# Both ends of the expert stage: where the first and last gathered rows go, and in what order

## The chip, the cores and the metric

The kernel runs on one core of a Trainium2 chip. The metric is the device time of one execution in microseconds (us). The core has TensorE (PE), VectorE (DVE), ScalarE (ACT) and GpSimd (POOL), which work side by side and wait for each other through semaphores. Transfers between the chip's main memory and the on-chip memory are made by 16 DMA engines; here SyncE (SP) issues the weight loads and POOL issues the gathers of single rows by index.

## What is computed

Two transformer blocks over 256 tokens of width 1024, in fp32. The first block (two kinds of attention, a gated feed-forward) and the attention and convolution of the second come first. The change lies in what follows, an expert layer with 16384 experts:

```python
def chunk(xc):                                  # 128 tokens at a time
    q = (xc @ peer_wq).reshape(TOKEN_CHUNK, PEER_HEADS, PEER_DQ)
    s1 = einsum('chd,nd->chn', q[..., :half], peer_keys[0])
    s2 = einsum('chd,nd->chn', q[..., half:], peer_keys[1])
    v1, i1 = top_k(s1, 16); v2, i2 = top_k(s2, 16)
    cand_s = v1[..., :, None] + v2[..., None, :]      # 256 candidates
    cand_i = i1[..., :, None] * 128 + i2[..., None, :]
    top_s, pos = top_k(cand_s, 16)
    e = take_along_axis(cand_i, pos)                  # 16 experts a head
    g = softmax(top_s)
    h = gelu(einsum('cd,chkd->chk', xc, peer_u[e]))
    return einsum('chk,chkd->cd', g * h, peer_v[e])
```

Then the result is added to x and normed once more. For each of 256 tokens and 8 heads, 16 rows of `peer_u` and 16 of `peer_v` (4 KB each) are read: 268 MB.

## The kernel before

**Groups, batches, rows.** The expert stage works in 16 groups: 2 tiles of 128 tokens by 8 heads. A group has 16 experts per token. A "row" below is one gather, `u_row{i}` or `v_row{i}`: 128 partitions (tokens) by 1024 floats, 512 KB, for expert number i of the group. Two rows make a batch, eight batches a group. There are 16 buffers for u rows and 16 for v rows, so 32 rows can be on their way or in use. In all 512 rows are gathered. `gather` issues the two of a batch, `fetch_u` and `fetch_v` (in the loop `next_u` and `next_v`) first wait until the batch's buffers are free (`u_free`, `v_free`).

**Who does what.** DVE makes the choice of a group (`choose(g, b)`: the 16 best of 128 by 128 scores), which gives the indices and raises `experts_ready`. POOL gathers. DVE takes the dot product of each u row with the tokens (`dot_products`), which frees the u buffers. ACT makes gelu of the 16 products and then 16 diagonal matrices from the weights (`diag_done`). PE adds the v rows, each multiplied by its diagonal matrix, into PSUM banks (`add_rows`), and frees the v buffers. In the last group DVE adds the batches of `SHARE` itself, into `hn`, and PE adds that sum through the identity matrix. A final norm follows: a sum of squares (ACT), a scale (DVE), four output transfers.

**Start of the stage.** The normed tokens are multiplied by the gain `gain2`: `hn` for both tiles, and once more into the PSUM banks `hn_tile[0]`. The weights come as pieces ("granules") of 128 by 2048 through a ring of three buffers each for the raw numbers (`raw`), the high part (`w_hi`, ACT) and the low part (`w_lo`). The low part is a subtraction, made by POOL in four pieces of 512 columns (`low_part`), and for the last four granules by DVE in one piece (`late_split`), since POOL is then to gather. The last eight granules, `wq0` to `wq7`, give the queries of the eight heads; `key_scores(h)` turns a query into scores, and ACT copies them to `match` (`match_done`).

**Buffers.** The u rows 0 to 11 (batches 0 to 5, `EARLY_U`) lie in space that is free by then. Rows 12 to 15 lie where `hT_hi` and `hT_lo` are, which PE reads until the last query, so POOL waits for `("query", 7)` before batch 6. The v rows lie in the ring of the weights. POOL's order is: u of group 0; then for group 1, batch by batch, two u rows, and two v rows of group 0; then the same in a loop for the following groups; then the v rows of group 15 alone.

What sets the order is the order in which each engine's program is written; no scheduler moves anything.

## Time and profile before

| | us |
|---|---|
| median of 3 runs | 1312.88 (1312.06 to 1313.31) |
| the profiled execution, its own time | 1310.45 |
| span of the profile | 1308.6 |
| first gather issued by POOL | 608.65 |
| last gather issued by POOL | 1282.04 |
| DMA busy (mean of 16 engines) in the loop | 410 GB/s |
| PE, DVE, POOL busy, share of the span | 81%, 55%, 69% |

Times inside the span count from its start. The page divides the span into 40 slices of 32.7 us. An fp32 matrix product by PE takes two passes and is shown as two instructions, so "x4" of PE at the end are two products. "Idle before" and its releaser tell what an engine waited for.

### The profile page before, as it was taken

What the parts mean: (1) busy time and instruction counts of PE and PEld (TensorE: products, weight loads), DVE (VectorE), ACT (ScalarE), POOL (GpSimd) and SP (SyncE); (2) the same over time, 40 slices, a digit from 0 to 9 for tenths busy, and PEclk for the clock granted to TensorE, in tenths of its full rate; (3) what the DMA queues carried; (4) which work ended last, traced back from release to release, by engine and by line L of the source; (5) the groups of instructions that cost most, each with busy time, mean ns of one, the idle gap of its engine ahead of it and who ended that gap; (6) DMA issues with size and microseconds to landing.
All of it is one profiled execution on the core that took longest, in us unless ns stands there. A gap on an engine that the chain in (4) does not pass through costs nothing.

```text
span 1308.6 us, 15510 instructions
## 1 busy us (share of the span) xinstructions
PE 1060.8 (81%) x5312; PEld 738.4 (56%) x5312; DVE 724.9 (55%) x1651; ACT 408.4 (31%) x711; POOL 901.6 (69%) x849
## 2 busy tenths in 40 slices
PE   5999989999999968989776776777767777767767
PEld 5989879899988866789622222222223222222222
DVE  3435333222170598639777656676567637677443
ACT  4345453544433524254322220222202220122202
POOL 5864438688889658447477777777777776777741
PEclk9999989999999989899989999999999999999999
DMA  6533223454555332035699999999999999999994
GB/s 232 192 134 125 97 97 142 165 177 178 194 180 194 118 120 97 2 114 193 213 411 409 409 409 410 410 410 410 409 410 409 409 409 409 409 409 410 409 410 169
DMA packets 86892, 356.97 MB, mean 273 GB/s; under 512 B 9648, under 2 KB 9776, under 8 KB 76720
## 3 DMA queue, kind: packets, MB, share of 16 engines
q0 software_dynamic: 73728, 268.47, 51.7%
q1 hardware_dynamic: 12672, 86.15, 18.3%
q10 hardware_dynamic: 432, 1.57, 0.4%
q8 instruction: 35, 0.57, 0.2%
q14 instruction: 25, 0.20, 0.0%
HBM read 355.10 MB, written 1.05 MB: 272 GB/s over the span
## 4 chain that ended last, share of the span: by engine, by line
PE 35%; POOL 23%; issue 14%; DMA 14%; DVE 12%; ACT 2%; POOLq 0%; DVEq 0%; ACTq 0%
POOL u_row L1847 11%; POOL v_row L1847 10%; PE bank L580 10%; PE bank L581 9%; PE bank L582 9%; DMA v_row<-peer_v_dram,expert 8%; DMA u_row<-peer_u_dram,expert 6%; DVE u_row L1721 2%; DVE conv_a L524 2%; POOL w_lo L1809 2%; PE bank L743 1%; PE bank L687 1%; PE bank L764 1%; PE bank L919 1%; PE bank L780 1%
## 5 line engine op out<-in xcount | busy, mean ns | idle before, releaser
L919 PE MATMUL bank<-v_row,diag 128*128 128x512 f32 x1000 | 468.4, 613 | 184.0 <-DMA v_row<-peer_v_dram,expert 182.4
L1809 POOL TENSOR_TENSOR w_lo<-raw,w_hi 128x512 fp32r<-128x512 f32 x300 | 385.2, 1316 | 188.4 <-ACT w_hi L1010 187.8
L919 PEld LDWEIGHTS bank<-v_row,diag 128*128 128x128 f32 x1000 | 183.1, 193 | 469.0 <-issue 318.8
L1721 DVE CUSTOM_DVE_ANT_0 u_row<-u_row,bank 128x1024 f32<-128x1024 f32 x256 | 299.2, 1218 | 181.0 <-DMA u_row<-peer_u_dram,expert 178.9
L1847 POOL DMA_INDIRECT u_row<-peer_u_dram,expert x256 | 247.5, 967 | 98.0 <-issue 72.9
L1847 POOL DMA_INDIRECT v_row<-peer_v_dram,expert x256 | 240.3, 939 | 91.7 <-issue 72.3
L580 PE MATMUL bank<-hT_hi,w_hi 128*128 128x256 f32 x672 | 192.2, 286 | 2.4 <-DVE hT_lo L1294 2.4
L581 PE MATMUL bank<-hT_lo,w_hi 128*128 128x256 f32 x672 | 190.5, 283 | 0.0
L582 PE MATMUL bank<-hT_hi,w_lo 128*128 128x256 f32 x672 | 190.5, 283 | 0.0
L1010 ACT ACTIVATE w_hi<-raw 128x2048 fp32r<-128x2048 f32 x79 | 150.8, 1910 | 111.5 <-PE bank L582 111.5
L1208 ACT ACTIVATE gelu<-dots 128x16 f32<-128x16 f32 x16 | 3.5, 216 | 501.6 <-DVE dots L1721 501.6
L580 PEld LDWEIGHTS bank<-hT_hi,w_hi 128*128 128x128 f32 x672 | 129.5, 193 | 4.9 <-issue 4.0
L581 PEld LDWEIGHTS bank<-hT_lo,w_hi 128*128 128x128 f32 x672 | 129.4, 193 | 0.0
L582 PEld LDWEIGHTS bank<-hT_hi,w_lo 128*128 128x128 f32 x672 | 129.3, 192 | 0.0
L1215 ACT ACTIVATE diag<-consts,mixw 128x128 f32<-128x128 f32 x256 | 76.5, 387 | 7.6 <-DVE mixw L1733 7.6
L580 PE MATMUL bank<-w_hi,hT_hi 128*128 128x256 f32 (+1 forms) x224 | 65.9, 294 | 13.3 <-issue 12.3
L581 PE MATMUL bank<-w_lo,hT_hi 128*128 128x256 f32 (+1 forms) x224 | 65.1, 291 | 0.0
L582 PE MATMUL bank<-w_hi,hT_lo 128*128 128x256 f32 (+1 forms) x224 | 64.9, 290 | 0.0
L1538 DVE TENSOR_TENSOR full<-full,bank 128x512 f32<-128x512 f32 x11 | 7.6, 687 | 103.0 <-PE bank L582 103.0
L580 PEld LDWEIGHTS bank<-w_hi,hT_hi 128*128 128x128 f32 x224 | 44.9, 201 | 14.8 <-issue 14.1
L524 DVE SCALAR_TENSOR_TENSOR conv_a<-conv_in,params,conv_a 128x256 f32<-128x256 f32 x75 | 52.5, 754 | 0.5
L1306 DVE TENSOR_TENSOR residual<-residual,bank 128x512 f32<-128x512 f32 x12 | 8.1, 685 | 67.3 <-PE bank L582 67.3
(233 smaller groups left out, 1400.5 us busy)
## 6 DMA issues: line engine op xcount, KB each, us to landing
raw<-stream_dram SPq DMA_DIRECT2D x79, 1024.0 KB, 4.8
u_row<-peer_u_dram,expert POOLq DMA_INDIRECT x256, 14.7
v_row<-peer_v_dram,expert POOLq DMA_INDIRECT x256, 15.2
residual<-x_in_dram SPq DMA_DIRECT2D x2, 512.0 KB, 5.0
out_dram<-residual SPq DMA_DIRECT2D x4, 256.0 KB, 2.0
consts<-consts_in_dram SPq DMA_DIRECT2D x1, 840.0 KB, 9.9
gain<-norm_final_dram ACTq DMA_DIRECT2D x1, 512.0 KB, 5.1
gain<-norm_g_dram ACTq DMA_DIRECT2D x1, 512.0 KB, 3.7
```

Source lines behind the costliest of these rows:

```text
L524: return eng.scalar_tensor_tensor(acc, conv_in[:, c, tap:tap + T], tap_weight(tap, c), acc, ALU.mult, ALU.add)
L580: mm(out_ap, left[0], right[0], start=first, stop=False, skip_group_check=resumed)
L581: mm(out_ap, left[0], right[1], start=False, stop=False, skip_group_check=resumed)
L582: return mm(out_ap, left[1], right[0], start=False, stop=last, skip_group_check=resumed)
L687: ins = nc.tensor.transpose(bank[:, c * P:(c + 1) * P], source(c), ident)
L743: ins = mm(bank[:, i * nk:(i + 1) * nk], queries[rows, h // 2, t * P:(t + 1) * P], key_of(h)[rows, 0:nk], start=True, stop=True)
L919: ins = mm(accs[half][:, :], diag[:, 2 * m + i, :], row[:, half * 512:(half + 1) * 512], start=False, stop=True, skip_group_check=True)
L1010: activation(w_hi[n % RING][:, :], raw[n % RING][:, :], ACT.Copy).then_inc(high_done, 1)
L1215: ins = activation(diag[:, i, :], ident, ACT.Copy, scale=mixw[:, i:i + 1])
L1721: ins = v.tensor_tensor_reduce(out=row_of_u, in0=row_of_u, in1=hn_tile[t][:, :], scale=1.0, scalar=0.0, op0=ALU.mult, op1=ALU.add, accum_o ...
L1809: ins = nc.gpsimd.tensor_tensor(w_lo[r][:, cols], raw[r][:, cols], w_hi[r][:, cols].bitcast(F32), ALU.subtract)
L1847: nc.gpsimd.indirect_dma_start(rows[2 * m + i][:, :], None, table_in, bass.IndirectOffsetOnAxis(ap=expert[:, b, 2 * m + i:2 * m + i + 1], ...
```

## The change

The edits belong together by the buffers that they use.

1. **Products by the gain.** The two products into `hn` are made by POOL, between its low parts of `wq1` and `wq2`. DVE waits for them (`hn_done`) before the first choice. `hn_tile[0]` is no product any more but a copy of `hn`, made after the first choice.
2. **First choice.** It copies its scores from the PSUM bank and not from `match`; it still waits for `match_done`. PE may start the scores of head 2, which take the same bank, only once the first choice is done (`experts_ready`).
3. **Homes of the rows.** The u rows 12 to 15 lie in `raw1` and `raw2`. Their first gathers wait for the second and third `late_split` and not for the last query. The v rows 0 and 1 lie in `raw0`, rows 2 to 13 in `w_hi` and `w_lo`, rows 14 and 15 in `hT_hi`.
4. **Order.** DVE makes the third late split before the first dot products and the fourth after two batches. POOL gathers all 16 u rows of group 1, then waits for the last query, then gathers the 16 v rows of group 0.
5. **Last v rows.** The v rows of group 15 go into the u buffers, each batch as soon as the dot products of group 15 have freed it. The last row has a semaphore of its own.
6. **Row by row.** `SHARE` gets batch 7, of which DVE takes the first row alone. PE takes the last row, and works by halves of 512 columns; ACT squares the first half when it is done.

```diff
-SHARE = (2, 4, 6)
+SHARE = (2, 4, 6, 7)
...
-        u_cols = [m0 + i * D for i in range(2 * EARLY_U)] + [x0 + 4 * D + i * D for i in range(2 * (BATCHES - EARLY_U))]
+        u_cols = [m0 + i * D for i in range(2 * EARLY_U)] + [GRAIN + i * D for i in range(2 * (BATCHES - EARLY_U))]
+        v_cols = [0, D] + [RING * GRAIN + i * D for i in range(2 * BATCHES - 4)] + [x0 + 4 * D, x0 + 5 * D]
...
-        v_rows = [at(f"v_row{i}", i * D, [P, D]) for i in range(2 * BATCHES)]
+        v_rows = [at(f"v_row{i}", col, [P, D]) for i, col in enumerate(v_cols)]
...
                 ps.copied(pe, ("query", h))
+                if h == 2:
+                    pe.wait_ge(experts_ready, 1)
...
-            for m in range(BATCHES):
-                if m == BATCHES - 1:
+            for m in range(BATCHES - 1):
+                if m not in SHARE:
+                    pe.wait_ge(u_in[m], (g + 2) * PAIR_IN)
+                    add_rows(accs, m, rows_of(u_rows, m))
+            pe.wait_ge(last_in, 16)
+            for half in range(2):
+                cols = slice(half * 512, (half + 1) * 512)
+                mm(accs[half][:, :], diag[:, ETOP - 1, :], u_rows[ETOP - 1][:, cols], start=False, stop=True, skip_group_check=True)
+                if half == 0:
                     pe.wait_ge(share_done, 1)
-                    for half in range(2):
-                        mm(accs[half][:, :], ident, hn[:, 0, half * 512:(half + 1) * 512], start=False, stop=True,
-                           skip_group_check=True)
-                if m not in SHARE:
-                    pe.wait_ge(v_in[m], (g + 1) * PAIR_IN)
-                    ins = add_rows(accs, m, rows_of(v_rows, m))
-            ins.then_inc(v_free, BATCHES)
+                mm(accs[half][:, :], ident, hn[:, 0, cols], start=False, stop=True,
+                   skip_group_check=True).then_inc(v_free, BATCHES // 2)
...
-                act.wait_ge(v_free, BATCHES * NH * (t + 1))
                 for half in range(2):
+                    act.wait_ge(v_free, BATCHES * NH * (t + 1) - (BATCHES // 2 if t and half == 0 else 0))
...
-            dve.wait_ge(gain2_done, 16)
-            for t in range(TT):
-                v.tensor_tensor(hn[:, t, :], xs[:, t, :], gain2[:, :], ALU.mult)
-            for t in range(TT):
-                ps.copied(dve, ("norm", 3, t, 1))
-            settle(v.tensor_tensor(hn_tile[0][:, :], xs[:, 0, :], gain2[:, :], ALU.mult))
...
+            dve.wait_ge(hn_done, TT)
...
+                if isinstance(g, int) and g == 0:
+                    both = ps.bank(("match", 0))[:, 0:2 * NKEY]
...
             choose(0, 0)
+            for t in range(TT):
+                ps.copied(dve, ("norm", 3, t, 1))
+            settle(v.tensor_copy(hn_tile[0][:, :], hn[:, 0, :]))
...
-                dve.wait_ge(v_in[m], TT * NH * PAIR_IN)
-                for i in range(2):
-                    w, row_of_v = mixw[:, 2 * m + i:2 * m + i + 1], v_rows[2 * m + i][:, :]
+                dve.wait_ge(u_in[m], TT * NH * PAIR_IN + (PAIR_IN if m < BATCHES - 1 else 16))
+                for i in range(2 if m < BATCHES - 1 else 1):
+                    w, row_of_v = mixw[:, 2 * m + i:2 * m + i + 1], u_rows[2 * m + i][:, :]
...
-            low_parts(before, NGRAN - LATE)
+            low_parts(before, NGRAN - LATE - 2)
+            pool.wait_ge(gain2_done, 16)
+            for t in range(TT):
+                pool.wait_ge(normed, TT * len(TURNED) - TT + t + 1)
+                nc.gpsimd.tensor_tensor(hn[:, t, :], xs[:, t, :], gain2[:, :], ALU.mult).then_inc(hn_done, 1)
+            for n in range(NGRAN - LATE - 2, NGRAN - LATE):
+                low_part(n, n % RING)
...
-                if m == EARLY_U:
-                    ps.full(pool, ("query", NH - 1))
+                if m >= EARLY_U:
+
+                    pool.wait_ge(late_split_done, LATE - RING + 1 + m - EARLY_U)
                 fetch_u(0, m, m + 1)
...
                 fetch_u(1, m, BATCHES + m + 1)
+            ps.full(pool, ("query", NH - 1))
+            for m in range(BATCHES):
                 gather(peer_v, v_rows, v_in, 0, m)
...
-                fetch_v(g % 3, m, (g - 1) * BATCHES + m + 1)
+                pool.wait_ge(u_free, (g + 1) * BATCHES + m + 1)
+                gather(peer_v, u_rows, u_in, g % 3, m, last_in if m == BATCHES - 1 else None)
```

On POOL, at the start of the gathers: the last u rows of group 0, and what follows. The numbers behind `u_row_` and `v_row_` are names of buffers: 76 to 91 are u rows 0 to 15, 92 to 107 are v rows 0 to 15, and `filled_bank0` is here the last query. Before:

```order
L1847 DMA u_row_88<-peer_u_dram,expert 128x1024 [waits u_batches_free,filled_bank0]
L1847 DMA u_row_89<-peer_u_dram,expert 128x1024
L1847 DMA u_row_90<-peer_u_dram,expert 128x1024 [waits u_batches_free]
L1847 DMA u_row_91<-peer_u_dram,expert 128x1024
L1847 DMA u_row_76<-peer_u_dram,expert 128x1024 [waits u_batches_free,experts_ready]
L1847 DMA u_row_77<-peer_u_dram,expert 128x1024
L1847 DMA v_row_92<-peer_v_dram,expert 128x1024
L1847 DMA v_row_93<-peer_v_dram,expert 128x1024
```

The same place now, and the point further on at which the v rows begin:

```order
L1860 DMA u_row_88<-peer_u_dram,expert 128x1024 [waits u_batches_free,late_split_done]
L1860 DMA u_row_89<-peer_u_dram,expert 128x1024
L1860 DMA u_row_90<-peer_u_dram,expert 128x1024 [waits u_batches_free,late_split_done]
L1860 DMA u_row_91<-peer_u_dram,expert 128x1024
L1860 DMA u_row_76<-peer_u_dram,expert 128x1024 [waits u_batches_free,experts_ready]
L1860 DMA u_row_77<-peer_u_dram,expert 128x1024
...
L1860 DMA u_row_91<-peer_u_dram,expert 128x1024
L1860 DMA v_row_92<-peer_v_dram,expert 128x1024 [waits filled_bank0]
L1860 DMA v_row_93<-peer_v_dram,expert 128x1024
```

The wait for the last query moved from ahead of row 12 of the gathers to ahead of row 32, behind all u rows of group 1.

On DVE, between the end of the second choice (`expert`) and the first dot products (the `ISA` rows; their accumulator reads stand between them). Before:

```order
L1702 SCALAR_TENSOR_TENSOR expert<-c_part 128x16 [waits dve_step]
L1739 TENSOR_TENSOR w_lo_56<-raw_50,w_hi_53 128x2048 [waits high_done,experts_ready]
L1721 ISA u_row_76,dots<-u_row_76,bank_7 128x1024 [waits u_in0]
L1721 ISA dots 128x1
L1721 ISA u_row_77,dots<-u_row_77,bank_7 128x1024
L1721 ISA dots 128x1
L1721 ISA u_row_78,dots<-u_row_78,bank_7 128x1024 [waits u_in1]
L1721 ISA dots 128x1
L1721 ISA u_row_79,dots<-u_row_79,bank_7 128x1024
L1721 ISA dots 128x1
L1739 TENSOR_TENSOR w_lo_57<-raw_51,w_hi_54 128x2048 [waits high_done]
```

And now:

```order
L1707 SCALAR_TENSOR_TENSOR expert<-c_part 128x16 [waits dve_step]
L1744 TENSOR_TENSOR w_lo_56<-raw_50,w_hi_53 128x2048 [waits high_done,experts_ready]
L1744 TENSOR_TENSOR w_lo_57<-raw_51,w_hi_54 128x2048 [waits high_done]
L1726 ISA u_row_76,dots<-u_row_76,bank_7 128x1024 [waits u_in0]
L1726 ISA dots 128x1
L1726 ISA u_row_77,dots<-u_row_77,bank_7 128x1024
L1726 ISA dots 128x1
L1726 ISA u_row_78,dots<-u_row_78,bank_7 128x1024 [waits u_in1]
L1726 ISA dots 128x1
L1726 ISA u_row_79,dots<-u_row_79,bank_7 128x1024
L1726 ISA dots 128x1
L1744 TENSOR_TENSOR w_lo_55<-raw_49,w_hi_52 128x2048 [waits high_done]
```

The second and third late splits now stand back to back, and the fourth comes where the third was.

On PE, the end of its program, from batch 5 of the last group. Before:

```order
L919 MATMUL bank<-v_row_102,diag 128x512 [waits v_in5]
L919 MATMUL bank<-v_row_102,diag 128x512
L919 MATMUL bank<-v_row_103,diag 128x512 x2
L940 MATMUL bank<-hn,consts 128x512 [waits share_done]
L940 MATMUL bank<-hn,consts 128x512
L919 MATMUL bank<-v_row_106,diag 128x512 [waits v_in7]
L919 MATMUL bank<-v_row_106,diag 128x512
L919 MATMUL bank<-v_row_107,diag 128x512 x2
```

And now:

```order
L924 MATMUL bank<-u_row_86,diag 128x512 [waits u_in5]
L924 MATMUL bank<-u_row_86,diag 128x512
L924 MATMUL bank<-u_row_87,diag 128x512 x2
L948 MATMUL bank<-u_row_91,diag 128x512 [waits last_row_in]
L951 MATMUL bank<-hn,consts 128x512 [waits share_done]
L948 MATMUL bank<-u_row_91,diag 128x512
L951 MATMUL bank<-hn,consts 128x512
```

Behind `share_done` stood six products (twelve passes); now three (six passes) stand there.

## Rows read from the trace of the kernel before

**Rows 1.** The page, section 2: the DMA rate in 40 slices of the span.

```profile
GB/s 232 192 134 125 97 97 142 165 177 178 194 180 194 118 120 97 2 114 193 213 411 409 409 409 410 410 410 410 409 410 409 409 409 409 409 409 410 409 410 169
```

**Rows 2.** Stretches: length, busy per engine, granted clock of PE, DMA share, GB/s.

```profile
628.00:632.00 4.00, 4.00 (x36) 4.00 (x35) 4.00 (x8) 1.20 (x2) 1.47 (x1) 1.00 0.87 313
632.00:636.00 4.00, 4.00 (x36) 4.00 (x35) 4.00 (x6) 0.42 (x1) 0.00 (x0) 1.00 0.07 24
636.00:640.00 4.00, 4.00 (x36) 4.00 (x36) 3.99 (x8) 0.78 (x2) 0.00 (x0) 1.00 0.00 0
640.00:644.00 4.00, 4.00 (x36) 4.00 (x35) 0.00 (x0) 1.19 (x2) 1.23 (x2) 1.00 0.00 0
644.00:648.00 4.00, 1.75 (x5) 0.45 (x3) 0.00 (x0) 3.56 (x5) 3.08 (x4) 1.00 0.96 293
648.00:652.00 4.00, 0.00 (x0) 0.00 (x0) 2.37 (x4) 0.00 (x0) 3.09 (x4) 0.85 0.93 309
...
1286.00:1287.00 1.00, 1.00 (x4) 0.42 (x3) 0.62 (x1) 0.00 (x0) 0.00 (x0) 1.00 0.33 131
1296.00:1297.00 1.00, 0.14 (x1) 0.00 (x0) 1.00 (x1) 0.00 (x0) 0.00 (x0) 1.00 0.03 12
```

**Rows 3.** The timeline of POOL: start, duration, what, idle before.

```profile
608.65 3.06 POOL L1847 DMA_INDIRECT u_row<-peer_u_dram,expert  x1 [3.17 <-DVE expert L1702]
...
619.69 3.01 POOL L1847 DMA_INDIRECT u_row<-peer_u_dram,expert  x1 [0.30 <-issue]
...
626.72 2.75 POOL L1847 DMA_INDIRECT u_row<-peer_u_dram,expert  x1 [0.30 <-issue]
642.46 0.94 POOL L1847 DMA_INDIRECT u_row<-peer_u_dram,expert  x1 [12.99 <-PE bank L582]
...
647.43 0.93 POOL L1847 DMA_INDIRECT u_row<-peer_u_dram,expert  x1 [0.30 <-issue]
```

**Rows 4.** The timeline of DVE, same columns: choices, late splits, a dot product.

```profile
598.22 0.89 DVE L1684 COPY gain<-match 128x256 f32<-128x256 f32 x1 [1.45 <-ACT match L1192]
...
608.39 2.29 DVE L1739 TENSOR_TENSOR w_lo<-raw,w_hi 128x2048 fp32r<-128x2048 f32 x1
610.60 0.28 DVE L1684 COPY gain<-match 128x256 f32<-128x256 f32 x1
...
619.60 2.29 DVE L1739 TENSOR_TENSOR w_lo<-raw,w_hi 128x2048 fp32r<-128x2048 f32 x1
...
670.51 1.22 DVE L1721 CUSTOM_DVE_ANT_0 u_row<-u_row,bank 128x1024 f32<-128x1024 f32 x1 [2.75 <-DMA u_row<-peer_u_dram,expert]
```

**Rows 5.** Single lines' instructions: the tile copy, PSUM operands, POOL's low parts.

```profile
L1760 DVE COPY bank<-hn x1: 1228/1228/1228, 940.8 to 940.8; 128x1024 f32<-128x1024 f32 x1
...
L1294 DVE TENSOR_TENSOR hT_lo<-bank,hT_hi x16: 680/686/693, 16.2 to 591.4; 128x512 fp32r<-128x512 f32 x16
...
L1809 POOL TENSOR_TENSOR w_lo<-raw,w_hi x20: 1270/1302/2270, 570.3 to 604.2; 128x512 fp32r<-128x512 f32 x20
```

**Rows 6.** The timeline of POOL before the first gather, and of PE's key scores.

```profile
570.30 15.38 POOL L1809 TENSOR_TENSOR w_lo<-raw,w_hi 128x512 fp32r<-128x512 f32 x12 [30.26 <-ACT w_hi L1010]
593.22 7.05 POOL L1809 TENSOR_TENSOR w_lo<-raw,w_hi 128x512 fp32r<-128x512 f32 x4 [7.53 <-ACT w_hi L1010]
...
615.47 1.06 PE L905 MATMUL bank<-params,query 128*128 128x128 f32 x8
```

**Rows 7.** The chain of waits at the end, in order of time.

```profile
1294.56 1.30 DVE hn L1780
...
1295.88 1.30 DVE hn L1780
...
1297.22 1.98 PE bank L940 x4
1299.20 3.45 PE bank L919 x8
...
1302.67 1.27 ACT full L1227 x4
```

More of the change, by code:

```diff
@@ L501, in bass_two_blocks_kernel @@
         match_done = sem("match_done")
+        hn_done = sem("hn_done")
         u_free = sem("u_batches_free")
@@ L511, in bass_two_blocks_kernel @@
         share_done = sem("share_done")
+        last_in = sem("last_row_in")
         fout_done = sem("fout_done")
@@ L1682, in choose @@
                 dve.wait_ge(match_done, g + 1)
-                both = match[:, :, :].rearrange("p g n -> p (g n)")[:, bass.ds(g * 2 * NKEY, 2 * NKEY)]
+                if isinstance(g, int) and g == 0:
+                    both = ps.bank(("match", 0))[:, 0:2 * NKEY]
+                else:
+                    both = match[:, :, :].rearrange("p g n -> p (g n)")[:, bass.ds(g * 2 * NKEY, 2 * NKEY)]
                 settle(v.tensor_copy(s_work[:, 0, :, :].rearrange("p w n -> p (w n)"), both))
@@ L1839, in _, with gather @@
                     done += 1
-            low_parts(before, NGRAN - LATE)
+            low_parts(before, NGRAN - LATE - 2)
[5 more added lines that the diff above has]
+                low_part(n, n % RING)
             u_count = pool.alloc_register("u_count")
             v_count = pool.alloc_register("v_count")
-            def gather(table_in, rows, arrived, b, m):
+            def gather(table_in, rows, arrived, b, m, last=None):
                 for i in range(2):
@@ L1848, in gather @@
                         rows[2 * m + i][:, :], None, table_in,
-                        bass.IndirectOffsetOnAxis(ap=expert[:, b, 2 * m + i:2 * m + i + 1], axis=0)).then_inc(arrived[m], 16)
+                        bass.IndirectOffsetOnAxis(ap=expert[:, b, 2 * m + i:2 * m + i + 1], axis=0)).then_inc(arrived[m] if i == 0 or last is None else last, 16)
             def fetch_u(b, m, count):
```

9 lines of the change are left out of this document (4 added, 5 removed).

## The prediction

> **What bounds the kernel now.** The page's second section comes first. From the 21st slice to the 39th the DMA engines move 409 to 411 GB/s without a dip [rows 1]; that is the loop over the groups, and everything else in it waits for rows. At 0.524 MB a row this is 1.28 us a row, while POOL can issue one in 0.94 + 0.30 = 1.24 us [rows 3]. So the length of the loop is bytes over rate, and this change takes away no byte: all 512 rows are still gathered. It can gain only where the DMA engines are not full, which is ahead of the loop and behind it. The second view, stretches of 4 us, shows the place ahead: in 628 to 652 the rates are 313, 24, 0, 0, 293 and 309 [rows 2]. Against 410 this is 4 x (97 + 386 + 410 + 410 + 117 + 101) / 410 = 14.8 us of empty DMA time. The timeline of POOL names the cause: twelve rows are issued from 608.65 on, the last at 626.72, and the thirteenth at 642.46 after 12.99 us of idling that ends with PE, the last query [rows 3]. Behind the loop, nearly all engines are done at 1286, when the rate falls to 131; a small remainder trickles on and is over within 1296 to 1297 [rows 2]. Then comes a chain that no transfer hides: two steps of DVE from 1294.56, four passes of PE, eight passes of PE, then ACT [rows 7].
>
> I number the gathers 0 to 511 in the order of POOL. Row 16 is the first row of group 1; it is issued at 647.43 now [rows 3]. From there on, both kernels are limited by the DMA engines, so the time at which row 16 is issued shifts all that follows.
>
> **The first choice.** It starts when ACT has copied the scores, and still does. DVE's three products by the gain end before that and were waiting time anyway, so moving them gains nothing. What gains is the first copy: 0.89 us in the first choice, where POOL works on low parts, and 0.28 in the second, where it does not [rows 4]. From PSUM it should cost more than 0.28 and less than 0.69, which is what 512 columns with a PSUM operand take [rows 5]; I take 0.44, so row 0 is issued at 608.65 - 0.45 = 608.2. Bounds: 608.0 to 608.7.
>
> **The products on POOL.** Twelve pieces take from 570.30 to 585.68, then POOL idles 7.53 us until ACT delivers the next high part [rows 6]. The two products equal four pieces of 512 columns at 1.30 us = 5.2 us, at the worst piece's 2.27 us 9.1 us [rows 5]. The first fits in the idle time: cost nothing. The second ends at 594.8 and pushes the low part of wq2 by 1.6 us, which PE wants only after wq1. The choice wants `hn` at 598.2 [rows 4], so it waits in neither case.
>
> **PE's new wait.** Behind it in PE's queue stand the scores of head 2 and the weights wq4 to wq7. PE gets there at 615.47 [rows 6]; the first choice is done by 608.4. Slack 7 us, cost nothing. The last query is now asked for by POOL only at row 32, near 656, while it is full at 642.3.
>
> **The burst of u rows.** This is the main term. The late splits of DVE and the gathers collide: the split at 608.39 goes with a gather of 3.06 us at 608.65, the one at 619.60 with 3.01 at 619.69, and 2.75 at 626.72 belongs to the third [rows 3, 4]. Against 0.94 that is 2.1, 2.1 and 1.8, on average 2.0 us lost by POOL per split. Now all four splits fall into the issue of rows 0 to 15. DVE after the change: choice done 607.9, tile copy 1.23 [rows 5] to 609.2, split to 611.4, second choice (9.0 us as from 610.60 to 619.60 [rows 4]) to 620.4, splits two and three to 624.9, four dot products to 629.4, fourth split to 631.6. POOL: rows 0 to 15 at 1.24 us are 19.9 us, four splits 8.0, and 0.5 more because two splits stand back to back and together last 4.6: row 16 is issued at 608.2 + 19.9 + 8.5 = 636.6. The waits for the second and third split (624.9) are over when POOL reaches rows 12 and 14, at about 629.8 and 633.5. **Gain 647.43 - 636.6 = 10.8 us.** Bounds: 9.5, if the tile copy blocks a gather as a split does; 13, if gathers that began before a split pass unharmed; and 14.8 as the most that the hole holds.
>
> Does a new wait eat it? Row 16 + 2m needs the dot products of batch m of group 0. Batches 2 to 7 are twelve rows at 1.22 us [rows 4] from 631.6 on, so the last is done by 646.3, and POOL wants it at 636.6 + 14 x 1.24 = 654. The third choice follows four dot products of group 1 and the fourth waits for all v rows of group 0: row 47 is issued at 636.6 + 31 x 1.24 = 675 and lands some 7 us later (row 29, issued near 663.5, was in use at 670.51 [rows 4]), so the choice is done near 691; POOL needs it at row 80, near 716. Slack 25 us. So I let the 10.8 us reach the end.
>
> **The rule against it.** The rows show three gathers that lasted until shortly after a split had ended [rows 3, 4]. The Trainium skill, page "SBUF — State Buffer", section "SBUF: two separate sides", says that a lock on a shared port pair is taken by a VectorE operation with two SBUF inputs only against a GpSimd operation that reads SBUF, and lets only two-port operations such as a copy keep GpSimd from writing descriptors. Read strictly, the four splits would cost the gathers nothing and row 16 would come at 628.1; the DMA limit of 14.8 us would then bound the gain. The trace speaks against that reading.
>
> **The v rows of the last group.** They wait for dot products of group 15 and no longer for PE's sums of group 14. At that time some twenty rows are on their way, so an earlier issue feeds no idle engine: cost and gain nothing.
>
> **The end, row by row.** Before: the DVE steps from 1294.56 end at 1297.17, twelve passes of PE until 1302.65, that is 0.45 us each, then 1.27 us of ACT [rows 7]. After, in the same frame: DVE has a third row, 1.30 us, and ends at 1298.5; all transfers have landed by 1297 [rows 2], so neither this row nor PE's last row comes late. Then six passes, 2.75 us, until 1301.3. ACT has squared the first half meanwhile; two halves took it 1.27 us, so one takes at most 0.8, until 1302.1, where it was 1303.94. **Gain 1.8 us**; bounds 0 (last row lands late) and 2.5.
>
> **Sum.** 10.8 + 1.8 = 12.6 us. The profiled execution took 1310.45 and would take 1297.9; its own time lies 2.4 us below the median of the runs shown. From the median: 1312.88 - 12.6 = 1300.3 us, 0.96% faster.
>
> **Rivals.**
> A. *Splits do not block*: the long gathers have another cause, which does not come back in the burst; the gain at the head is then the whole hole of 14.8 instead of 10.8, time 1296.3. Against it stand three rows; 6%. (This is what the page's strict reading would give.)
> B. *The burst is held by DVE.* A wait takes the place of the one removed: the fourth split and the dot products come late, for instance because the blocked gathers make the rows of batches 2 to 7 land late, and POOL waits for free u buffers. If this costs 4 us, the time is 1304.3. For it: the dot products begin 3 us later than now, with splits ahead of them; against it: 8 us of slack. 15%.
> C. *The head start is lost in the loop.* The remainder behind 1286 shows that one part of the DMA work runs 10 us behind the rest [rows 2]. If that lag belongs to the full stretch and grows with its length, part of the head start is paid back; half of it lost gives 1305.7. Against it: the hole held no transfer at all, so nothing can have caught up in it. 6%.
> D. *Slower: the products on POOL hold the choice.* One mechanism: two products by POOL, DVE waits for `hn_done`, the indices come late, and all gathers with them. Each us behind 598.2 is a us at the end. It needs the products to end at 598.2 + 12.6 = 610.8 to eat the whole gain, 12 us each where four pieces at their worst give 9.1 for both. With 14 us each: 1312.9 - 12.6 + 17 = 1317. 3%.
> E. *It does nothing*: the wait for the last query was not what held the DMA engines, or another takes its place exactly: 1312.9. The idle time of 12.99 us next to rates of 24, 0 and 0 speaks against it; 3%.
>
> **How the numbers follow.** My forecast has 67%, and its own bounds, 9.5 + 0 to 13 + 2.5, give 1297.4 to 1303.4. A and B lie on its two sides, C just beyond. The range 1296.5 to 1304.5 holds the forecast nearly whole, most of B and half of A. A measurement of this kernel tells about 0.2%, 2.6 us, from no change. Forecast, A, B and C are faster by more than that: 94%; E is within: 3%; D is slower: 3%.
>
> **What would show it.** Row 12 issued without an idle time behind row 11; no 4 us stretch below 200 GB/s between 612 and 656; four gathers of 2.7 us or more, or one of over 4; row 16 at 636 to 637; the rate of 410 in the loop as before; the nearly common end of the engines near 1275; behind `share_done` six passes of PE. I am wrong if POOL shows idle time ended by DVE in rows 16 to 31, if the first choice starts behind POOL's products, or if the rate in the loop has changed.

## The result and the profile after

| | before | after |
|---|---|---|
| median (lowest to highest) | 1313.46 us (1312.06 to 1315.86, 8 runs) | 1298.2 us (1296.37 to 1301.69, 7 runs) |
| profiled execution: own time, span | 1310.45, 1308.6 | 1298.72, 1296.9 |
| ratio of the times, with its 95% interval | | 0.9885 (0.9869 to 0.9901) |

The kernel is 15.3 us faster by the medians; 12.6 were forecast. By the ratio the gain is 15.1 us, between 13 and 17. The time of 1298.2 lies in the range.

The two profiled spans differ by 11.7 us only. That is no contradiction. The part ahead of the expert stage varies by up to 7 us from profile to profile, whatever the kernel: PE begins the first key scores at 596.32 before, at 598.80 after, and at 603.57 in one of the experiments. So I measure the stage from that point, in all profiles alike:

| us | before | after |
|---|---|---|
| first key scores to row 0 | 12.33 | 12.09 |
| row 0 to row 16 | 38.78 | 25.84 |
| row 16 to DVE's last chain | 647.13 | 647.82 |
| DVE's last chain to ACT's last square | 9.37 | 7.61 |
| the stage | 707.61 | 693.36 |

The stage runs from the first key scores to the end of ACT's last square. It became 14.25 us shorter: 0.24 by the choice, 12.94 in the burst (rows 0 to 15), 1.76 at the end, less 0.69 that is given back between row 16 and the last chain.

The DMA rate by slices, of the page after, answers to [rows 1]:

```profile
GB/s 232 195 131 130 99 98 130 147 195 180 178 188 194 116 153 98 1 66 151 370 410 409 409 410 409 410 410 410 409 410 409 409 409 409 409 409 409 410 410 181
```

The 20th slice rose from 213 to 370; the loop still runs at 409 to 411. Stretches of 4 us of after show the same place closely, as [rows 2] do before; the last two lines are the remainder behind the loop:

```profile
612.00:616.00 4.00, 4.00 (x36) 4.00 (x35) 3.90 (x11) 2.50 (x3) 3.39 (x3) 1.00 0.68 166
616.00:620.00 4.00, 4.00 (x36) 4.00 (x35) 3.79 (x17) 1.56 (x3) 3.07 (x4) 1.00 0.96 387
620.00:624.00 4.00, 4.00 (x36) 4.00 (x35) 3.79 (x12) 1.44 (x1) 2.92 (x3) 1.00 1.02 400
...
632.00:636.00 4.00, 4.00 (x36) 4.00 (x35) 4.00 (x6) 0.71 (x2) 3.39 (x3) 1.00 0.94 346
636.00:640.00 4.00, 4.00 (x36) 4.00 (x35) 4.00 (x9) 1.20 (x2) 3.09 (x4) 1.00 0.88 294
...
1275.00:1276.00 1.00, 1.00 (x4) 0.43 (x3) 1.00 (x1) 0.00 (x0) 0.00 (x0) 1.00 0.60 238
1276.00:1277.00 1.00, 1.00 (x4) 0.52 (x3) 0.00 (x0) 0.00 (x0) 0.00 (x0) 1.00 0.10 41
```

The three empty stretches at 24, 0 and 0 GB/s are gone. The lowest is now 166, ahead of everything else in the burst. POOL's timeline of after tells why, and what the splits cost; it answers to [rows 3]:

```profile
610.89 1.15 POOL L1860 DMA_INDIRECT u_row<-peer_u_dram,expert  x1 [3.17 <-DVE expert L1707]
612.35 2.65 POOL L1860 DMA_INDIRECT u_row<-peer_u_dram,expert  x1 [0.30 <-issue]
615.31 0.94 POOL L1860 DMA_INDIRECT u_row<-peer_u_dram,expert  x1 [0.30 <-issue]
...
622.87 0.94 POOL L1860 DMA_INDIRECT u_row<-peer_u_dram,expert  x1 [0.31 <-issue]
624.12 2.10 POOL L1860 DMA_INDIRECT u_row<-peer_u_dram,expert  x1 [0.30 <-issue]
626.52 1.90 POOL L1860 DMA_INDIRECT u_row<-peer_u_dram,expert  x1 [0.30 <-issue]
628.72 0.94 POOL L1860 DMA_INDIRECT u_row<-peer_u_dram,expert  x1 [0.30 <-issue]
...
632.46 2.73 POOL L1860 DMA_INDIRECT u_row<-peer_u_dram,expert  x1 [0.30 <-issue]
...
636.73 0.94 POOL L1860 DMA_INDIRECT u_row<-peer_u_dram,expert  x1 [0.30 <-issue]
```

These are rows 0, 1, 2, 8, 9, 10, 11, 14 and 16. Between rows 11 and 12 POOL idles no longer. Beside them DVE's timeline of after, with the choice's copy and the splits, as [rows 4]:

```profile
600.73 0.42 DVE L1689 COPY gain<-bank 128x256 f32<-128x256 f32 x1 [6.24 <-ACT match L1199]
...
611.90 2.29 DVE L1744 TENSOR_TENSOR w_lo<-raw,w_hi 128x2048 fp32r<-128x2048 f32 x1
...
623.11 4.49 DVE L1744 TENSOR_TENSOR w_lo<-raw,w_hi 128x2048 fp32r<-128x2048 f32 x2
...
632.09 2.29 DVE L1744 TENSOR_TENSOR w_lo<-raw,w_hi 128x2048 fp32r<-128x2048 f32 x1
```

Read the two side by side. Row 1 starts 0.45 us behind a split and ends at 615.00, 0.8 us behind that split's end at 614.19. Row 8 starts at 622.87, ahead of the double split at 623.11, and takes its usual 0.94. Row 9 starts within the first half of the double split and ends at 626.22, 0.9 us behind that half (623.11 + 2.25 = 625.36). So one gather slips in at the boundary of two adjacent splits.

The chain of waits at the end of after, in order of time, answers to [rows 7]:

```profile
1284.55 1.29 DVE hn L1787
...
1285.87 1.30 DVE hn L1787
...
1287.19 1.30 DVE hn L1787
...
1288.62 1.10 PE bank L951 x2
1289.72 0.86 PE bank L948 x2
1290.58 0.87 PE bank L951 x2
...
1291.47 0.70 ACT full L1234 x2
```

Three DVE steps and six passes, as forecast. The x2 of ACT is one square and the reading of its sum; the other square is over by then.

### The profile page after: what moved, and what is told of

It reads as the page before. It is cut to its first block, busy times and chain, and to the rows that moved or that the text cites. A ratio compares the mean times of both kernels' runs of the same rounds, so it can differ in the third digit from the quotient of the medians.

```text
span 1296.9 us, 15506 instructions
## 1 busy us (share of the span) xinstructions
PE 1059.6 (82%) x5308; PEld 741.1 (57%) x5308; DVE 723.4 (56%) x1650; ACT 408.9 (32%) x711; POOL 906.1 (70%) x851
## 4 chain that ended last, share of the span: by engine, by line
PE 39%; DMA 17%; DVE 16%; POOL 15%; issue 10%; ACT 1%; DVEq 0%; POOLq 0%; ACTq 0%
PE bank L583 10%; PE bank L584 10%; PE bank L585 10%; DMA u_row<-peer_u_dram,expert 8%; DMA v_row<-peer_v_dram,expert 8%; POOL u_row L1860 8%; POOL v_row L1860 7%; DVE u_row L1726 4%; PE bank L924 3%; DMA u_row<-peer_v_dram,expert 2%; PE bank L746 1%; PE bank L690 1%; POOL w_lo L1816 1%; DVE conv_a L527 1%; PE bank L767 1%
## 5 line engine op out<-in xcount | busy, mean ns | idle before, releaser
L924 PE MATMUL bank<-v_row,diag 128*128 128x512 f32 x960 | 448.2, 613 | 171.4 <-DMA v_row<-peer_v_dram,expert 171.3
L924 PEld LDWEIGHTS bank<-v_row,diag 128*128 128x128 f32 x960 | 176.3, 192 | 443.2 <-issue 320.8
L1860 POOL DMA_INDIRECT v_row<-peer_v_dram,expert x240 | 225.9, 941 | 73.1 <-issue 68.2
L584 PEld LDWEIGHTS bank<-w_lo,hT_hi 128*128 128x128 f32 x224 | 46.5, 208 | 0.0
```

The costliest lines, as they stand in the source:

```text
L584: mm(out_ap, left[0], right[1], start=False, stop=False, skip_group_check=resumed)
L924: ins = mm(accs[half][:, :], diag[:, 2 * m + i, :], row[:, half * 512:(half + 1) * 512], start=False, stop=True, skip_group_check=True)
L1860: nc.gpsimd.indirect_dma_start(rows[2 * m + i][:, :], None, table_in, bass.IndirectOffsetOnAxis(ap=expert[:, b, 2 * m + i:2 * m + i + 1], ...
```

## The experiments

My theory had three parts. The wait for the last query in front of row 12 makes the hole. In the burst each split holds a gather until its end. The end gains by its shorter chain, and by nothing else. The rival for the first is that another wait takes its place; for the second, that the gathers are long for another reason than the splits' two inputs in the on-chip memory (SBUF); for the third, that the earlier issue of the last v rows matters. Stage times below are measured as in the table above. Beside the first four kernels before had 1312.77 (23 runs); beside `split_twice`, `psum_instead`, `splits_apart` and `pieces4` 1313.93 (1 run); beside the last four 1312.3 (9 runs). A kernel with a single time is judged by its stage.

**Head and tail apart.** `head_only` is after with edits 5 and 6 taken back:

```diff
-SHARE = (2, 4, 6, 7)
+SHARE = (2, 4, 6)
...
-                pool.wait_ge(u_free, (g + 1) * BATCHES + m + 1)
-                gather(peer_v, u_rows, u_in, g % 3, m, last_in if m == BATCHES - 1 else None)
+                fetch_v(g % 3, m, (g - 1) * BATCHES + m + 1)
```

> The changed kernel with its end undone (v rows of group 15 in the v buffers, SHARE of three batches, PE's sums by batches as before); the start is kept. Theory: the gain is the closed hole in the gathers plus some 1.8 us at the end. Then row 16 is issued 25.8 us behind row 0 as in the changed kernel, the chain behind the last DVE step has twelve passes of PE again, and the time is 1.8 us above the changed kernel, 1300.0. Rival (part of the gain beyond the forecast comes from the buffers of the last v rows): 3 to 5 us above it, 1301 to 1303.

Measured: 1301.5 us (5 runs), ratio 0.9906 (0.989 to 0.9922); stage 694.74, 12.87 less than before and 1.38 more than after. The median, 3.3 above that of after, lies where the rival put it, but the intervals of the two ratios overlap; in the profile row 16 comes 25.82 us behind row 0 and the only part that is over 1 us longer is the last chain.

`tail_only` is before with edits 5 and 6 alone, the same lines the other way round.

> The kernel before with the end alone changed: v rows of group 15 in the u buffers, batch 7 row by row. Theory: six passes of PE instead of twelve behind the last DVE step, 1.8 us faster than before: 1311.7; row 16 still near 39 us behind row 0. Rival (earlier issue of the last v rows feeds idle engines): 4 us or more, 1309.5 or less.

Measured: 1310.66 us (12 runs), ratio 0.9985 (0.9972 to 0.9998); stage 705.90, 1.71 less. Its last chain takes 7.61 us as in after, that of `head_only` 9.38 as before. The two add up to 14.58, where both together give 14.25: the ends are independent within 0.3 us, and nearly nine tenths of the gain is the head.

**The wait alone.** `late_wait` is after with one line more, in front of row 12:

```diff
             for m in range(BATCHES):
                 if m >= EARLY_U:
+                    ps.full(pool, ("query", NH - 1))
                     pool.wait_ge(late_split_done, LATE - RING + 1 + m - EARLY_U)
```

> The changed kernel, but POOL waits for the last query ahead of batch 6 of group 0 again; homes, order and end are as changed. Theory: this wait alone makes the hole; POOL idles about 12 us behind row 11, row 16 comes 36 to 39 us behind row 0, and the time is 10.5 to 13 us above the changed kernel, 1309 to 1311. Rival (the order, all u rows of group 1 first, carries part of it): 1303 to 1307.

Measured: 1312.42 us (12 runs), ratio 0.9998 (0.9988 to 1.0008); stage 707.90. POOL's timeline has the hole back, at row 12:

```profile
626.48 0.93 POOL L1860 DMA_INDIRECT u_row<-peer_u_dram,expert  x1 [0.30 <-issue]
642.79 0.94 POOL L1860 DMA_INDIRECT u_row<-peer_u_dram,expert  x1 [15.37 <-PE bank L585]
```

Row 16 comes 51.16 us behind the first key scores, where before had 51.11. With all other edits in place this one line takes back the whole head. The median is 1.4 us above the most that I had expected, since I had expected the tail's gain to remain. In the profile it doesn't, since PE's clock fell in its last passes; stretches of 1 us of this run:

```profile
1299.00:1300.00 1.00, 0.74 (x1) 0.30 (x2) 0.66 (x5) 0.20 (x1) 0.00 (x0) 0.76 0.00 0
1300.00:1301.00 1.00, 1.00 (x3) 0.47 (x2) 1.00 (x2) 0.00 (x0) 0.00 (x0) 0.50 0.00 0
```

The granted clock goes from 1.00 (2.4 GHz) to 0.50 (1.2 GHz), and the last chain takes 9.30 us and not 7.61. In after it stayed at 1.00 to the end, although PE had idled alike, 1.29 and 0.50 us before its last rows. What decides between the two the runs don't show.

**The order of rows 16 to 47.** `interleaved` moves the v rows back between the u rows of group 1, with the wait for the last query behind the first pair:

```diff
                 fetch_u(1, m, BATCHES + m + 1)
-            ps.full(pool, ("query", NH - 1))
-            for m in range(BATCHES):
+                if m == 0:
+                    ps.full(pool, ("query", NH - 1))
                 gather(peer_v, v_rows, v_in, 0, m)
```

> The changed kernel, but group 1's u rows and group 0's v rows are gathered batch by batch again, so the wait for the last query stands behind row 17 and not behind row 31. Theory: POOL gets there some 29 us behind row 0, the last query is full some 34 us behind it, so POOL idles about 5 us; the DMA engines have some 5 us of rows queued, of which part covers it: 3 to 5 us above the changed kernel, 1301 to 1303. Rival (the queue covers it all, order is worth nothing): 1298.

Measured: 1303.56 us (6 runs), ratio 0.9935 (0.992 to 0.9951); stage 698.09, 4.73 more than after. POOL's timeline:

```profile
637.68 0.94 POOL L1860 DMA_INDIRECT u_row<-peer_u_dram,expert  x1 [0.30 <-issue]
644.74 0.94 POOL L1860 DMA_INDIRECT v_row<-peer_v_dram,expert  x1 [6.12 <-PE bank L585]
```

POOL idles 5.8 us more than the usual 0.3, and 4.7 of them reach the end. That the missing 1 us was covered by rows already queued would fit, but isn't shown by itself. The stage is 9.52 us shorter than before, 1.76 of it at the end: without the new order the head is worth 7.8 us, some three fifths, and the order adds the other 4.7.

**What a split costs.** Three variants of the code around the double split. `split_twice` makes one split more (into a buffer not in use then), behind the second choice:

```diff
             choose(1, 1)
+            dve.wait_ge(high_done, NGRAN - 2)
+            v.tensor_tensor(full[:, :, :].rearrange("p c t -> p (c t)"), raw[1][:, :], w_hi[1][:, :].bitcast(F32), ALU.subtract)
             late_split(NGRAN - 3)
```

> The changed kernel with one more subtraction on DVE (128x2048, both inputs in the on-chip memory, result into a scratch tile) right ahead of the second late split; the result is not used. Theory: a gather that starts while DVE runs such an operation ends only about 0.9 us behind it, so three such operations in a row cost POOL about 2 us more: row 16 is issued near 27.9 us behind row 0 instead of 25.8. Rival (the long gathers come from something else): row 16 stays at 25.8.

Measured: 1300.93 us (1 run); stage 693.83, 0.47 more than after. Row 16 comes at 26.78 behind row 0, 0.94 us later than in after, row 32 0.90. The direction is the theory's, the size less than half of its 2.1: a split right behind another delays POOL by 0.96 only, since its gather takes 1.90.

`psum_instead` spends about the same DVE time there, by two subtractions with one input in PSUM (`hn_tile[0]`) and one in SBUF:

```diff
             choose(1, 1)
+            dve.wait_ge(high_done, NGRAN - 2)
+            for i in range(2):
+                v.tensor_tensor(full[:, :, :].rearrange("p c t -> p (c t)")[:, i * D:(i + 1) * D], hn_tile[0][:, :], hn[:, 0, :], ALU.subtract)
             late_split(NGRAN - 3)
```

> The changed kernel with two subtractions of 128x1024 on DVE at the same place, one input in PSUM and one in the on-chip memory, about 2.4 us together; the result is not used. Theory (it is the two inputs in the on-chip memory that shut the gathers out): row 16 stays at 25.8 us behind row 0, within 0.7. Rival (any busy time of DVE holds the gathers): near 27.9.

Measured: 1297.33 us (1 run); row 32 at 45.50 us behind row 0, in after 45.75; stage 691.85, 1.51 less, of which 0.25 lies ahead of row 32. Row 16 comes at 23.83, 2.0 earlier than in after and outside the 0.7 that the theory allowed: the two operations push the fourth split behind it, so that the gather of row 16 itself is now the long one (2.73), and at row 17 the two kernels are within 0.3 us. The rival's 27.9 is far off. DVE's two operations first, then three gathers of that time:

```profile
623.21 2.35 DVE L1756 TENSOR_TENSOR full<-bank,hn 128x1024 f32<-128x1024 f32 x2
```

```profile
624.21 0.94 POOL L1863 DMA_INDIRECT u_row<-peer_u_dram,expert  x1 [0.30 <-issue]
625.45 0.93 POOL L1863 DMA_INDIRECT u_row<-peer_u_dram,expert  x1 [0.30 <-issue]
626.69 1.90 POOL L1863 DMA_INDIRECT u_row<-peer_u_dram,expert  x1 [0.31 <-issue]
```

One gather runs wholly beside the subtractions in 0.94; the second starts 0.03 us ahead of the first true split (625.48) and passes in 0.93; the third starts within that split and takes 1.90. A single gather would be little to go by, but the dot products of after also read one input from PSUM, and no gather beside them is held. The one below, one of 12 back to back, runs beside row 16 (636.73, 0.94):

```profile
636.57 1.21 DVE L1726 CUSTOM_DVE_ANT_0 u_row<-u_row,bank 128x1024 f32<-128x1024 f32 x1
```

Same time on DVE as one more split, no delay: what holds the gathers is the subtraction that reads two operands from SBUF, and not DVE's being busy. The Trainium skill, page "SBUF — State Buffer", section "SBUF: two separate sides", names two SBUF inputs as a condition for a lock on the shared ports, and the trace agrees: 2.10 and 1.90 us against 0.94. It ties that lock to a GpSimd operation that reads SBUF, and reports of `tensor_tensor`, the operation of the splits, that it did not stall DMA. Here it does, and the measurement decides. Whether it does so because a gather reads its row numbers (`expert`) from SBUF, no run tests.

`splits_apart` puts two batches of dot products between each pair of late splits:

```diff
             late_split(NGRAN - 3)
-            late_split(NGRAN - 2)
             dot_products(0, 0, range(0, 2))
+            late_split(NGRAN - 2)
+            dot_products(0, 0, range(2, 4))
             late_split(NGRAN - 1)
-            dot_products(0, 0, range(2, BATCHES))
+            dot_products(0, 0, range(4, BATCHES))
```

(A range counts batches, so four dot products stand between two splits.)

> The changed kernel with the late splits three and four where they stood before, each behind two batches of dot products. Theory (each split delays the gather that it meets until its own end, so only the phase counts): three splits fall ahead of row 16, which comes 23.5 to 25.8 us behind row 0, and the fourth makes a long gather behind it; the sum over rows 0 to 31 is within 1 us of the changed kernel's. Rival (two splits back to back cost only one delay): row 32 comes 1.5 to 2 us later than in the changed kernel, 47.5 instead of 45.75.

Measured: 1297.81 us (1 run); row 16 at 24.88 and row 32 at 46.58, 0.83 later than in after, both within the theory; stage 693.01, 0.35 less. The long gathers are 2.65, 2.11, 2.73 and 2.73 us: a split that stands alone costs 1.2 to 1.8, one right behind another 0.96. Back to back is the cheaper way to place two, but over the whole stage the difference is too small to be told.

**Short pieces.** `pieces4` is after with each late split made as four operations of 512 columns:

```diff
-                v.tensor_tensor(w_lo[n % RING][:, :], raw[n % RING][:, :], w_hi[n % RING][:, :].bitcast(F32),
-                                ALU.subtract).then_inc(late_split_done, 1)
+                step = GRAIN // 4
+                for i in range(4):
+                    cols = slice(i * step, (i + 1) * step)
+                    ins = v.tensor_tensor(w_lo[n % RING][:, cols], raw[n % RING][:, cols], w_hi[n % RING][:, cols].bitcast(F32),
+                                          ALU.subtract)
+                ins.then_inc(late_split_done, 1)
```

> The changed kernel with each late split made in four pieces of 512 columns. Theory (a gather is shut out only until the running instruction ends): a gather meets a piece of 0.6 us and gets in behind it, so no gather is longer than about 1.7 us and row 16 comes 21 to 24 us behind row 0, a gain of 2 to 4 us. Rival (DVE keeps the gather out over consecutive pieces): long gathers of 2 us or more stay, row 16 at 25.8 or later.

Measured: 1289.42 us (1 run; before beside it 1313.93); stage 685.81, 7.55 less than after. DVE's double split and POOL's gathers beside it, in this run:

```profile
621.68 5.01 DVE L1747 TENSOR_TENSOR w_lo<-raw,w_hi 128x512 fp32r<-128x512 f32 x8
```

```profile
620.64 0.94 POOL L1864 DMA_INDIRECT u_row<-peer_u_dram,expert  x1 [0.30 <-issue]
621.88 1.30 POOL L1864 DMA_INDIRECT u_row<-peer_u_dram,expert  x1 [0.31 <-issue]
623.48 0.94 POOL L1864 DMA_INDIRECT u_row<-peer_u_dram,expert  x1 [0.30 <-issue]
...
636.22 0.94 POOL L1864 DMA_INDIRECT u_row<-peer_u_dram,expert  x1 [1.70 <-DVE dots L1726]
```

The splits cost DVE 0.5 us more per pair (5.01 against 4.49) and POOL nearly nothing: no gather takes over 1.30. Row 16 comes at 20.64 behind row 0, 5.2 us earlier and a little earlier than I had forecast. Then POOL is ahead of DVE and waits 1.4 us for dot products at row 20, so at row 32 3.7 us are left. The other 3.8 us come in the loop, which I had not expected; I come back to them at the end.

`pieces4_choice_first` is that kernel with the first choice released by PE's scores themselves, and ACT's copy of them waiting for it:

```diff
                 bank = ps.full(act, ("match", h))
+                if h == 0:
+                    act.wait_ge(first_taken, 1)
...
-                    both = ps.bank(("match", 0))[:, 0:2 * NKEY]
+                    both = ps.full(dve, ("match", 0))[:, 0:2 * NKEY]
```

> The changed kernel with the late splits in four pieces, and the first choice started when PE has filled the bank, with ACT's copy of that bank behind it instead of ahead. Theory: the pieces give 4 to 5.5 us, the earlier choice 0.6 us: 1293 to 1294 if the stretch ahead of the stage is as in the median runs, and the stage (first choice's copy to last square) about 686.5 us as with the pieces alone, its start 0.6 us earlier behind the last key score. Rival (with gathers running freely POOL now waits for the dot products and gives the 0.6 us back): same time as with the pieces alone.

Measured: 1293.67 us (5 runs), ratio 0.9848 (0.9829 to 0.9867); stage 687.45. The pieces make a version that beats both kernels, but the new start of the choice doesn't help: its copy begins 0.63 us earlier behind the first key scores, and row 0 comes 0.44 us later than in `pieces4`. (The expectation counts the stage from that copy: 686.2 us, where it had 686.5, but `pieces4` has 683.9.) In DVE's and POOL's timelines of this kernel:

```profile
602.70 0.42 DVE L1692 COPY gain<-bank 128x256 f32<-128x256 f32 x1 [5.57 <-PE bank L911]
...
609.74 1.24 DVE L1703 TENSOR_SCALAR c_digit<-c_pos 128x16 uint32<-128x16 uint32 x1
610.90 0.16 DVE L1704 TENSOR_SCALAR c_digit<-c_pos 128x16 uint32<-128x16 uint32 x1
```

```profile
598.27 4.99 POOL L1828 TENSOR_TENSOR w_lo<-raw,w_hi 128x512 fp32r<-128x512 f32 x4 [2.43 <-ACT w_hi L1018]
605.69 5.26 POOL L1828 TENSOR_TENSOR w_lo<-raw,w_hi 128x512 fp32r<-128x512 f32 x4 [2.42 <-ACT w_hi L1018]
```

A step over 16 columns takes 1.24 us in place of the 0.17 of its neighbour in `pieces4`, and ends at 610.98, with POOL's low parts at 610.95. In `pieces4` POOL is through when DVE gets there. Both sides moved: DVE comes 0.6 us earlier, and POOL 0.6 later, since ACT's copy now stands behind DVE's and ahead of ACT's high part, for which POOL waits. So the new order ran into POOL's work, and the 1.1 us of one held step outweigh the 0.63 gained. DVE can be held beside POOL too, not only POOL beside DVE. The single time of 1289.42 and the median of 1293.67 can't be compared, since the part ahead of the stage differs; by the stage `pieces4` is 1.6 us shorter, 0.44 of it at row 0.

`before_pieces4` is before with the same pieces.

> The kernel before with nothing changed but the late splits in four pieces. Theory: its first twelve gathers end some 6 us earlier, but POOL then waits for the last query as before, so row 16 stays near 38.8 us behind row 0 and the stage is the same within 0.5 us. Rival (the pieces gain by themselves, wherever POOL waits): the stage is shorter by 3 us or more.

Measured: 1307.53 us (1 run); stage 703.48, 4.1 less than before. Row 16 comes at 51.22 as in before: with the hole in place, shorter splits can't move it. I had expected no gain, within 0.5; the number is the rival's (3 us or more). The 4.1 us all come between row 32 and the last chain.

**The rest.** `old_choice` takes edits 1 and 2 back on POOL and DVE (only PE's new wait stays); its core:

```diff
+                v.tensor_tensor(hn[:, t, :], xs[:, t, :], gain2[:, :], ALU.mult)
...
-                if isinstance(g, int) and g == 0:
-                    both = ps.bank(("match", 0))[:, 0:2 * NKEY]
-                else:
-                    both = match[:, :, :].rearrange("p g n -> p (g n)")[:, bass.ds(g * 2 * NKEY, 2 * NKEY)]
+                both = match[:, :, :].rearrange("p g n -> p (g n)")[:, bass.ds(g * 2 * NKEY, 2 * NKEY)]
```

> The changed kernel with the products by the gain on DVE and the first choice's scores from the copied tile, as before. Theory: the first copy takes 0.7 to 0.9 us again instead of 0.42, the stage is 0.3 to 0.5 us longer in total; nothing else moves. Rival (the tile copy that the changed kernel makes after the first choice costs the burst more than this gains): the stage is shorter by 0.3 us or more.

Measured: 1298.79 us (1 run); stage 694.23, 0.87 more than after, where 0.3 to 0.5 were forecast. The first copy takes 0.90 again and row 0 comes 0.24 us later. That nothing else moves was wrong: row 16 is a further 1.22 later, because the splits meet the gathers in another phase (there is no tile copy ahead of the first split, which starts at 610.04, just ahead of row 0 at 610.30): five are long (3.06, 3.02, 1.89, 2.74 and 1.15). Part of that is given back.

`old_homes_last` leaves the last v rows in their old buffers:

```diff
-                pool.wait_ge(u_free, (g + 1) * BATCHES + m + 1)
-                gather(peer_v, u_rows, u_in, g % 3, m, last_in if m == BATCHES - 1 else None)
+                pool.wait_ge(v_free, (g - 1) * BATCHES + m + 1)
+                gather(peer_v, v_rows, v_in, g % 3, m, last_in if m == BATCHES - 1 else None)
```

> The changed kernel with the v rows of group 15 gathered into the v buffers, each batch when PE has added that of group 14, as before; batch 7 is still done row by row. Theory: the last gathers are issued up to 8 us later but land at the same times, so the stage is the same within 0.4 us. Rival (the earlier issue is part of the gain at the end): 1 us or more longer.

Measured: 1300.72 us (1 run); stage 694.89, 1.53 more than after, which taken alone would be the rival's number. But it isn't made where the rival says. The last pair is issued 3.8 us later behind row 16 than in after, yet row 16 to DVE's last chain takes 647.68, in after 647.82. The last chain takes 9.30 us, with the clock at 0.62 between 1288 and 1292 (1.00 in after): its last passes ran slower, as in `late_wait`. So the earlier issue is worth nothing, and row by row is the whole of the tail.

## Why the prediction was right, and where its size was off

1. **The bound** was right. The loop runs at 409 to 411 GB/s, and `late_wait` and `interleaved` show that POOL's idle time ahead of it passes to the end nearly whole. What ends last, though, is a small part of the DMA work that lags 9 us behind the full stretch.
2. **The first choice.** The copy was put at 0.44 and measured 0.42. In after it starts 0.1 us behind the end of POOL's low part, so this row alone doesn't show that the PSUM source made it short; in `pieces4_choice_first` it takes 0.42 with POOL's low part running beside it. Of 0.47 us saved 0.24 reached row 0, because the sum of the candidates (`gain<-s_top`), beside POOL's next low part, took 1.25 us where it took 1.04 before (0.42 in the second choice). Too large by 0.2.
3. **Products on POOL, PE's wait.** Both cost nothing. `hn` is done at 593.2 of after, 7.5 us ahead of the copy at 600.73. Here is the row of POOL's timeline of after:

```profile
588.08 5.13 POOL L1851 TENSOR_TENSOR hn<-normed_tokens,gain 128x1024 f32<-128x1024 f32 x2
```

4. **The burst is the step that was mis-sized**, in the words of the prediction, "four splits 8.0, and 0.5 more". The loss of POOL was 25.84 - 19.9 = 5.9 us, not 8.5; of this the four splits made 5.6. I had counted 2.0 us for every split, the mean of three that stood alone and whose gather began soon after them. Only two of four fell so (1.7 and 1.8 us); the double split cost 1.16 + 0.96, because row 8 had started ahead of it and because one gather gets in at the boundary. I had named the first of these as the bound of 13 us; row 16 came 13.2 earlier. Row 16 stands at 636.73 in the trace, almost the forecast 636.6, but that is luck, two errors that cancel: this execution reached the stage 2.5 us later.
5. **What would show it.** Row 12 without idle time: yes. No stretch below 200: no, 612 to 616 has 166, since row 1 took 2.65 us with only one row on its way. Four gathers of 2.7 us: no, one of 2.73, one of 2.65, two of about 2. The common end of the engines at 1275 to 1276: yes.
6. **The rivals.** A (splits don't block) fell with the long gathers. B fell: no idle time ended by DVE in rows 16 to 31. C had seen something real, but small: of 13.2 us at row 16 only 0.69 were given back, and most of it lies in the lag of the last part behind the rest, 8.6 us before and 9.0 after (from the common end of the DMA engines to DVE's last chain; how it is read stands in the last section). D and E fell with point 3 and `late_wait`; in D two products of 14 us each would end 15.5 us behind 598.2, not 17, so its time should have read 1315.8.
7. **The end.** Forecast 1.8, measured 1.76 in the last chain, 1.71 in `tail_only`.
8. **The sum.** 13.18 + 1.76 - 0.69 = 14.25 in the profiles, where 12.6 was forecast; the medians say 15.3, with an interval of the ratio of some 2 us to each side. So the excess over the forecast is 1.7 us in the profiles, which the smaller loss in the burst (2.6), the smaller gain of the choice (-0.2) and what is given back (-0.7) account for; the further 1 us of the medians is within the interval.

## What to carry over

When DMA engines are the bound of a long loop, ask when the first item of that loop is issued: here one line in front of the 13th of 512 gathers cost 13 us, and a home for four rows that was free earlier, with an order that asks for the late buffers last, removed it. Long VectorE subtractions with both inputs in SBUF held up the issue of gathers by GpSimd; short pieces, or one input in PSUM, took the delay away. A cost of one collision shouldn't be multiplied by the number of operations: what it is depends on which of the two starts first.

## What the runs showed that I had not expected

**Pieces make the loop faster, too.** The late splits lie ahead of the loop, and yet the kernels with pieces gain 3.8 us (over after) and 4.1 us (over before) inside it. The first dot product of batch 7, which waits for its row in every group, shows where. DVE's timeline of after, two successive groups:

```profile
1053.61 1.22 DVE L1726 CUSTOM_DVE_ANT_0 u_row<-u_row,bank 128x1024 f32<-128x1024 f32 x1 [2.75 <-DMA u_row<-peer_u_dram,expert]
...
1097.45 1.22 DVE L1726 CUSTOM_DVE_ANT_0 u_row<-u_row,bank 128x1024 f32<-128x1024 f32 x1 [2.75 <-DMA u_row<-peer_u_dram,expert]
```

and of `pieces4`, the same groups:

```profile
1049.06 1.22 DVE L1726 CUSTOM_DVE_ANT_0 u_row<-u_row,bank 128x1024 f32<-128x1024 f32 x1 [2.75 <-DMA u_row<-peer_u_dram,expert]
...
1090.02 1.22 DVE L1726 CUSTOM_DVE_ANT_0 u_row<-u_row,bank 128x1024 f32<-128x1024 f32 x1 [2.75 <-DMA u_row<-peer_u_dram,expert]
```

A group of 32 rows takes 40.96 us in `pieces4` here and 43.84 in after. From one group to the next, over the last 13 steps, this time is 40.96 plus a multiple of 0.96. Over these steps after has nine such extras and before ten; `pieces4` and `before_pieces4` have five each. The kernels with pieces lose none at three steps where the others lose three, one and one; in the last step `pieces4` loses one that after doesn't. That makes four of 0.96, the 3.8 us.

The gain isn't in the mean rate. Counted from row 32, the DMA engines' busy share falls below a half at the same time in all four kernels, within 0.9 us (618.7, 618.9, 619.6 and 619.1 behind it, for before, after, `pieces4` and `before_pieces4`, read in stretches of 0.25 us). What differs is how long a small remainder runs on behind that until DVE's last chain starts: 8.6, 9.0, 4.5 and 3.9 us. In `pieces4`:

```profile
1270.00:1271.00 1.00, 1.00 (x4) 0.43 (x3) 0.77 (x1) 0.00 (x0) 0.00 (x0) 1.00 0.59 238
1276.00:1277.00 1.00, 0.69 (x2) 0.00 (x0) 0.96 (x2) 0.00 (x0) 0.00 (x0) 1.00 0.06 25
```

A share of 0.06 is one engine of 16: one engine, or one at a time, runs behind the rest, and the pieces shorten its lag. The DMA queues in 700 to 1250, first of after, then of `pieces4`, differ in the packets that fetch instructions (and in 40 of some 61800 packets of rows):

```profile
q14 instruction: 12, 0.10, 0.0%
```

```profile
q14 instruction: 7, 0.06, 0.0%
```

Before has 13 and `before_pieces4` 9. In all 14 profiles the three kernels with pieces have 7 to 9 and take 623.0 to 625.3 us from row 32 to the last chain; the other eleven have 12 or 13 and take 626.7 to 627.9. It would fit that each fetch delays one DMA engine's share of the rows, and that DVE's longer program moves where the fetches fall. That is a reading of counts that go together but don't match one to one (9, 10, 5 and 5 extras beside 12, 13, 7 and 9 packets). `split_twice` and `psum_instead`, one and two operations longer, kept 12. No run changed the program's length by itself, so the cause stays open, and with it half of what `pieces4` gains.

**PE's clock at the very end** is worth another 1.7 us that no edit was meant to change: 7.61 us for the last chain at a granted clock of 1.00, 9.30 in `late_wait`, where it fell to 0.50, and in `old_homes_last`. PE's idle times ahead of it are the same in all three, 1.29 and 0.50 us.
